# Two `up` steps in a row, and residual, shared down and loads dealt behind them, in the opening of a mixture-of-experts stage

## The chip, the cores and the metric

The kernel runs on one core of a Trainium2 chip. The metric is the device time of one execution in microseconds (us). Timed runs give a median; a separate, profiled execution gives the rows of the trace, in us from the start of its span.

## What is computed

One layer over 256 tokens of 1024 channels, in float32: a token mixer (a convolution branch, a gated recurrence and a sparse attention, gated and projected), a normalisation, and a mixture of experts with another normalisation. The change lies in the last part:

```python
scores = jax.nn.sigmoid((xb @ router_w).astype(jnp.float32))
_, sel = lax.top_k(scores + router_b.astype(jnp.float32), TOPK_EXPERTS)
w = jnp.take_along_axis(scores, sel, axis=-1)
w = w / jnp.sum(w, axis=-1, keepdims=True) * ROUTE_SCALE
gates = jnp.sum(jax.nn.one_hot(sel, N_EXPERTS, dtype=jnp.float32) * w[..., None], axis=1)
a, u = jnp.split(jnp.einsum('td,edf->tef', xb, w_gu), 2, axis=-1)
h = jax.nn.silu(a) * u * gates[..., None].astype(xb.dtype)
routed = jnp.einsum('tef,efd->td', h, w_dn)
a_s, u_s = jnp.split(xb @ ws_gu, 2, axis=-1)
return routed + (jax.nn.silu(a_s) * u_s) @ ws_dn
```

There are 32 experts, of which each token takes 4, and a shared expert that takes every token. The residual `ALPHA * h` is added ahead of the last normalisation. Each expert has 2 MB of `up` weights (`w_expert_gu`, 1024 x 512) and 1 MB of `down` weights (`w_expert_dn`, 256 x 1024), 96 MB in all.

## The kernel before

Each engine has a program of its own, written out by hand, and waits on semaphores; nothing reorders it.

**Experts and pairs.** The 32 experts are worked on in 16 pairs (`NPAIR`). Every expert has 32 places for tokens of each of the two blocks of 128 tokens. Eight `gather` steps (`gather`, matmuls of L1665) multiply the tokens, split into a high and a low part, by one-hot matrices, which sorts them by expert; step n fills two PSUM banks, and ScalarE and VectorE copy one each to `xT` (`take_xT`). The first four steps fill the part of the lists on which pairs 0 to 3 draw, the later four the rest. `gather_taken(n)` lets TensorE wait for both copies of step n. POOL copies the tokens of a pair from `xT` to `xw` (L585), with two buffers, and counts `s_xw` up by 4 a pair.

**A pair on TensorE.** `up(p, ks)` (L1705) multiplies the tokens of pair p by its `up` weights, in eight steps k of two matmuls each; steps 0 to 3 and 4 to 7 are the halves of `up`, and the end of each half counts `s_gh` up. It sums in bank 2 + p % 2. ScalarE's `silu_up(p)` (L797) and VectorE's `hidden(p)` (L1289) make the hidden values; `turn_hidden(p)` (L1713) transposes them, ScalarE copies the transpose (`take_hidT`, L803), and `down(p)` (L1727) multiplies by the `down` weights into banks 0 and 1, one half of the columns at a time, each half counting `s_dn` up. Behind each half ScalarE (`y_high`, L822) and VectorE (`y_low`, L1314) take two results each. On both engines these four stand ahead of the `silu_up` and `hidden` of the next pair. Behind every second pair `add_all` (L1688) brings the outputs back to token order. In the loop over pairs, one quarter of `up(p + 1)` stands ahead of `turn_hidden(p)`, one behind it, then `down(p)`, then the second half of `up(p + 1)`.

**The opening.** Two other tasks lie among the first pairs: `add_residual(b)` (L1635), which starts the sums of a token block in banks 4 to 7, and `shared_down(b)` (L1734), which adds the shared expert to them. Block 0 of both comes ahead of the first `up`. Before the change, block 1 of both lies between the two halves of `up(0)`, and `up(1)` is dealt in pieces among `gather(4)` to `gather(7)`, its second half behind `down(0)`.

**Weights and places.** The weights of experts come in units of 1 MB. `JOBS` lists the halves of `up` and the `down` in the order of use, two units a job, so job i is units 2i and 2i + 1: job 0 and 1 are the halves of `up(0)`, 2 the first half of `up(1)`, 3 `down(0)`, 4 the second half of `up(1)`, 5 the first half of `up(2)`, 6 `down(1)`, 7 the second half of `up(2)`, and so on. There are places for 16 units, eight jobs, in the ring and in the pool; job i goes where job i - 8 was:

```python
                elif u % 2 == 0:
                    units_free(sp, *JOBS[u // 2 - NJOB])
                load_unit(u)
```

SP issues all these loads (L450 `up`, L453 `down`) in one order, given by the tuple at L469, and `units_free` lets it wait for the step of TensorE that frees the place. So SP stands still at the first unit whose place is not free, and all units behind it in the tuple stand with it. Unit 14 is special: its place holds the shared expert's `down` weights, and it waits for `s_sdn`, the end of `shared_down(1)`. Units 16 and 17 wait for the first half of `up(0)`, 18 and 19 for the second, 20 and 21 for the first half of `up(1)`, 22 and 23 for `down(0)`, 24 and 25 for the second half of `up(1)`, 26 and 27 for the first half of `up(2)`, 28 and 29 for `down(1)`.

Of the kernel before, what the change touches and what calls it, by code (L numbers as in the profile page):

```python
# [32 lines left out]
P = 128  # L33
# [4 lines left out]
KD = D // P  # L38
# [16 lines left out]
NPAIR = NE // 2  # L55
# [17 lines left out]
def build(nc, x, ln_in_g, ln_in_b, w_in, b_in, conv_dw, conv_b, conv_ln_g, conv_ln_b, w_conv_proj,  # L73
# [8 lines left out]
    with ctx:  # L82
# [110 lines left out]
        hid_s = h[:, 0, 2 * SEQ:4 * SEQ].rearrange("p (f t) -> p f t", f=2)  # L193
# [55 lines left out]
        def banks(a, n=1):  # L249
            return ps[:, a:a + n, :].rearrange("p b n -> p (b n)")  # L250
# [184 lines left out]
        def _(sp):  # L435
# [19 lines left out]
            for n, (src, k, w) in enumerate(stream):  # L455
# [10 lines left out]
                if n >= WSLOTS:  # L466
                    sp.wait_ge(s_turn, free_at[n - WSLOTS])
                sp.dma_start(slot(n, k, w), src).then_inc(s_w[n % WSLOTS], 16)
            for u in (*range(4, 12), 15, 12, 13, 16, 17, 14, *range(18, 6 * NPAIR)):  # L469
                if u < NUNIT:  # L470
                    if u == 15:
                        sp.wait_ge(s_turn, free_at[15])
                    elif u == 14:
                        sp.wait_ge(s_sdn, 1)
                    elif u % 2 == 0:
                        sp.wait_ge(s_turn, free_at[16 + (u - 4) // 2])
# [3 lines that stand above are left out]
# [872 lines left out]
        def _(pe):  # L1352
            T = nc.tensor
# [276 lines left out]
            def add_residual(b):  # L1630
                pe.wait_ge(s_ir, 1)
                pe.wait_ge(s_hl, b + 1)
                for half in range(2):
                    for m, part_ in enumerate((h_high[b], h_low[b])):
                        T.matmul(banks(4 + 2 * b + half), ident_r[:, :], dealt(part_[:, :])[:, half * HP:(half + 1) * HP, :],  # L1635
                                 start=(m == 0), stop=False)
# [21 lines left out]
            def gather(n):  # L1658

                b = n // 2 % TB  # L1660
                pe.wait_ge(s_oh, n // 2 + 1)
                for k in range(4):
                    c = slice((4 * (n % 2) + k) * P, (4 * (n % 2) + k + 1) * P)
                    for m, part_ in enumerate((h_high[b], h_low[b])):
                        ins = T.matmul(banks(gather_bank(n), 2)[:, k * SEQ:(k + 1) * SEQ], part_[:, c], one_hot[:, b, :],  # L1665
                                       start=(m == 0), stop=(m == 1))
                ins.then_inc(s_xp, 1)
# [30 lines left out]
            def up(p, ks):  # L1698
                bk = 2 + p % 2
                for k in ks:  # L1700
                    if k % 4 == 0:
                        units_arrived(pe, "up", p, k // 4)
                    for e in range(2):
                        w = unit("up", p, k // 4, e).rearrange("p (k n) -> p k n", k=KD // 2)
                        ins = T.matmul(banks(bk)[e * HP:(e + 1) * HP, :], xw[p % 2][:, k, e * HP:(e + 1) * HP], w[:, k % 4, :],  # L1705
                                       start=(k == 0), stop=(k == KD - 1))
                    if k % 4 == 3:
                        ins.then_inc(s_gh, 1)
# [19 lines left out]
                                               start=(f == 0), stop=(f == 1))  # L1728
                    ins.then_inc(s_dn, 1)

            def shared_down(b):
                for half in range(2):
                    for f in range(2):
                        ins = T.matmul(banks(4 + 2 * b + half), hid_s[:, f, b * P:(b + 1) * P],  # L1734
                                       w_sdn[:, f, half * 512:(half + 1) * 512], start=False, stop=False)
                return ins

            add_residual(0)
# [8 lines left out]
            pe.wait_ge(s_sh, 1)  # L1747
            arrived(pe, I_SDN)
            w_sdn = slot(I_SDN, 2, D)
            shared_down(0)  # L1750
            gather_taken(3)
            pe.wait_ge(s_xw, 4)
            up(0, range(0, 4))
            add_residual(1)
            shared_down(1).then_inc(s_sdn, 1)
            up(0, range(4, KD))
            for p in range(NPAIR):
                if p == 0:
                    gather(4)
                elif p % 2 == 0:  # L1760
                    add_all(p // 2 - 1)
                if p + 1 < NPAIR:
                    pe.wait_ge(s_xw, 4 * p + 8)
                    if p % 2:
                        pe.wait_ge(s_si, p // 2 + 1)
                    up(p + 1, range(0, 2))
                if p == 0:
                    gather_taken(4)
                    gather(5)
                turn_hidden(p)  # L1770
                if p % 2 == 0:
                    find_slot_info(p // 2)
                if p == 0:
                    up(1, range(2, 3))
                    gather_taken(5)
                    gather(6)
                    up(1, range(3, 4))
                    gather_taken(6)
                    gather(7)
                    gather_taken(7)  # L1780
                elif p + 1 < NPAIR:
                    up(p + 1, range(2, 4))
                down(p)
                if p + 1 < NPAIR:
                    up(p + 1, range(4, KD))
            add_all(NQUAD - 1)
            with pe.If(over(pe)):
# [67 lines left out]
```

## Time and profile before

| what | value |
| --- | --- |
| median of 3 timed runs | 586.84 us (586.75 to 587.05) |
| profiled execution | 587.86 us |
| its span | 585.9 us |
| mean granted clock of TensorE | 0.992 |
| TensorE busy | 561.6 us (96%) |
| VectorE, ScalarE, POOL busy | 281.8, 148.3, 47.8 us |
| read from HBM | 152.73 MB, 264 GB/s over the span |

The span runs from the first to the last instruction; the profiled execution's own time is 1.96 us longer. The stage of the experts takes the last 230 us. There TensorE and the transfers are both busy nearly throughout, so neither share says which of them sets the end; that is read from who waits for whom, and from the rate of the transfers slice by slice.

### The profile page before, as it was taken

The numbers are of one execution on the slowest core, as the hardware profiler recorded it, in microseconds if no ns is written. First come the engines' busy times: TensorE is split into PE (matmuls) and PEld (weight loads), VectorE is DVE, ScalarE is ACT, GpSimd is POOL, SyncE is SP. The second block draws the span as 40 slices with busy tenths as digits, with TensorE's granted clock in tenths as the row PEclk, the third lists the DMA queues.
The fourth block names the chain that finished last, engine by engine and source line by source line (L and its number), as shares of the span: only waits on it lengthen the run. The fifth ranks groups of instructions, "written<-read, shape, count | busy, mean of one in ns | idle before, by whom it ended". The sixth has DMA issues, their size and how long they took to land.

```text
span 585.9 us, 7946 instructions
## 1 busy us (share of the span) xinstructions
PE 561.6 (96%) x3156; PEld 355.7 (61%) x3156; DVE 281.8 (48%) x574; ACT 148.3 (25%) x268; POOL 47.8 (8%) x103
## 2 busy tenths in 40 slices
PE   9999999999999999999999999999999999988783
PEld 7888888856888898888854783423323233232221
DVE  3236998869887831221123674343323433222226
ACT  5211112671412220000001220332222322222224
POOL 3111000000001000120001102001101011010000
PEclk9999999999999999999999999999999999999898
DMA  9998844134400049189054854899999999999991
GB/s 271 385 389 294 304 171 170 63 143 144 144 2 2 1 148 368 58 277 378 1 222 188 322 201 160 309 406 422 420 421 419 421 420 423 421 419 422 421 381 74
DMA packets 39718, 155.38 MB, mean 265 GB/s; under 512 B 3482, under 2 KB 5776, under 8 KB 27392
## 3 DMA queue, kind: packets, MB, share of 16 engines
q1 hardware_dynamic: 37232, 147.88, 65.0%
q0 software_dynamic: 1744, 5.68, 2.7%
q10 hardware_dynamic: 704, 1.29, 0.7%
q8 instruction: 26, 0.43, 0.3%
q14 instruction: 12, 0.10, 0.0%
HBM read 152.73 MB, written 2.11 MB: 264 GB/s over the span
## 4 chain that ended last, share of the span: by engine, by line
PE 78%; DMA 8%; DVE 7%; SPq 4%; ACT 2%; issue 1%; DVEq 0%; ACTq 0%
PE ps L1371 36%; PE ps L1705 17%; PE ps L1727 8%; DMA ring<-in_w_expert_gu 5%; PE ps L1379 5%; DMA ring<-in_w_in 3%; PE ps L1688 2%; PE ps L1616 2%; SPq L450 1%; PE ps L1524 1%; PE ps L1734 1%; PE ps L1665 1%; SPq L453 1%; PE ps L1495 1%; PE ps L1713 1%
## 5 line engine op out<-in xcount | busy, mean ns | idle before, releaser
L1371 PE MATMUL ps<-hT,ring 128*128 128x256 f32 x864 | 192.6, 380 | 1.7 <-DMA ring<-in_w_in 1.4
L1371 PEld LDWEIGHTS ps<-hT,ring 128*128 128x128 f32 x864 | 162.8, 190 | 25.1 <-issue 3.3
L1705 PE MATMUL ps<-ring,hT 128*64 128x512 f32 x368 | 87.3, 610 | 5.1 <-DMA ring<-in_w_expert_gu 3.7
L1314 DVE SCALAR_TENSOR_TENSOR y_low<-ps,pool,y_high 64x512 fp32r<-64x512 f32 x32 | 24.0, 750 | 75.3 <-ACT y_high L822 73.3
L1705 PEld LDWEIGHTS ps<-ring,hT 128*64 128x64 f32 x368 | 24.1, 138 | 55.1 <-issue 43.8
L1727 PE MATMUL ps<-ring,consts 128*32 128x512 f32 x416 | 47.3, 595 | 2.8 <-DMA ring<-in_w_expert_dn 1.4
L1007 DVE SCALAR_TENSOR_TENSOR pool<-pool 128x256 f32<-128x256 f32 x120 | 47.8, 477 | 0.3
L1371 PE MATMUL ps<-pool,ring 128*128 128x256 f32 x192 | 45.4, 379 | 0.0
L1115 DVE SCALAR_TENSOR_TENSOR pool<-pool,ps 128x256 f32<-128x256 f32 x16 | 6.7, 421 | 68.9 <-ACT pool L750 68.9
L1371 PEld LDWEIGHTS ps<-pool,ring 128*128 128x128 f32 x192 | 36.5, 190 | 5.0
L585 POOL COPY hT<-pool 128x256 f32 x64 | 24.4, 426 | 182.4 <-PE ps L1705 161.3
L822 ACT ACTIVATE y_high<-ps,pool 64x512 fp32r<-64x512 f32 x32 | 21.8, 682 | 57.7 <-PE ps L1727 57.7
L1705 PE MATMUL ps<-pool,hT 128*64 128x512 f32 x144 | 33.5, 600 | 2.7 <-POOL hT L585 1.4
L1727 PEld LDWEIGHTS ps<-ring,consts 128*32 128x32 f32 x416 | 12.6, 109 | 35.2 <-issue 30.2
L750 ACT ACTIVATE pool<-ps,params 128x256 f32<-128x256 f32 x24 | 11.3, 472 | 81.5 <-PE ps L1371 81.5
L1289 DVE TENSOR_TENSOR pool<-pool,ps 128x256 f32<-128x256 f32 x16 | 10.0, 624 | 41.5 <-ACT pool L797 41.5
L1379 PE MATMUL ps<-ring,pool 128*128 128x512 f32 x64 | 27.8, 592 | 0.0
L1314 DVE SCALAR_TENSOR_TENSOR h_low<-ps,pool,h_high 64x512 fp32r<-64x512 f32 x32 | 24.0, 750 | 1.0
L1705 PEld LDWEIGHTS ps<-pool,hT 128*64 128x64 f32 x144 | 9.4, 136 | 22.4 <-issue 17.2
L822 ACT ACTIVATE h_high<-ps,pool 64x512 fp32r<-64x512 f32 x32 | 21.8, 682 | 0.8
L1379 PEld LDWEIGHTS ps<-ring,pool 128*128 128x128 f32 x64 | 12.1, 190 | 14.4 <-issue 14.3
L797 ACT ACTIVATE pool<-ps 128x256 f32<-128x256 f32 x16 | 6.2, 385 | 55.0 <-PE ps L1705 55.0
(300 smaller groups left out, 563.7 us busy)
## 6 DMA issues: line engine op xcount, KB each, us to landing
ring<-in_w_expert_gu SPq DMA_DIRECT2D x46, 1024.0 KB, 18.0
ring<-in_w_in SPq DMA_DIRECT2D x14, 2048.0 KB, 13.1
ring<-in_w_expert_dn SPq DMA_DIRECT2D x26, 1024.0 KB, 22.4
pool<-in_w_expert_gu SPq DMA_DIRECT2D x18, 1024.0 KB, 12.8
pool<-in_w_expert_dn SPq DMA_DIRECT2D x6, 1024.0 KB, 19.0
ring<-in_w_out SPq DMA_DIRECT2D x2, 2048.0 KB, 13.8
ring<-in_w_att_proj SPq DMA_DIRECT2D x1, 2048.0 KB, 8.4
ring<-in_w_conv_proj SPq DMA_DIRECT2D x1, 2048.0 KB, 7.7
```

The costliest lines, as they stand in the source:

```text
L585: pool_e.tensor_copy(xw[p % 2][:, :, c:c + CAP], xT[:, :, b * LIST:(b + 1) * LIST][:, :, bass.ds(first_places[b][e], CAP)]).then_inc(s_xw, 1)
L750: nc.scalar.activation(gate_tmp[:, n % 2, :], banks(t % 2)[:, 0:SEQ], ACT.Tanh, scale=0.5, bias=col(B_GATE + 8 * BRANCH[br][0] + m)).then_ ...
L822: nc.scalar.activation(y_high[b][rows, half * 512:(half + 1) * 512], banks(half)[rows, :], ACT.Copy, scale=slot_info[rows, p // 2 % 2, b, ...
L1007: ins = V.scalar_tensor_tensor(conv[:, c, :], src, dw[:, c, k:k + 1], conv[:, c, :], ALU.mult, ALU.add)
L1289: V.tensor_tensor(hid.rearrange("s (f p) -> s p f", f=2), silu_e.rearrange("s (p f) -> s p f", f=2), banks(2 + p % 2)[:, F_E:2 * F_E].rear ...
L1314: V.scalar_tensor_tensor(y_low[b][rows, c], banks(half)[rows, :], slot_info[rows, quad % 2, b, 0:1], y_high[b][rows, c].bitcast(F32), ALU. ...
L1371: ins = T.matmul(dst, w[:, k, c0:c0 + m], src[:, k, :], start=(k == 0), stop=(k == nk - 1))
L1379: ins = T.matmul(dst, src[:, k, b * P:(b + 1) * P], w[:, k, c0:c0 + n], start=(k == 0), stop=(k == nk - 1))
L1616: ins = T.matmul(banks(6 + g)[:, f * SEQ + b * P:f * SEQ + (b + 1) * P], w[:, k, (2 * g + f) * P:(2 * g + f + 1) * P], hT[:, k, b * P:(b + ...
L1688: ins = T.matmul(banks(4 + 2 * b + half), token_of[b][:, :], part_[:, half * 512:(half + 1) * 512], start=False, stop=(last and m == 1))
L1705: ins = T.matmul(banks(bk)[e * HP:(e + 1) * HP, :], xw[p % 2][:, k, e * HP:(e + 1) * HP], w[:, k % 4, :], start=(k == 0), stop=(k == KD - 1))
L1727: ins = T.matmul(banks(half)[lo:lo + CAP, :], hidT[:, c:c + CAP], w[:, f, half * 512:(half + 1) * 512], start=(f == 0), stop=(f == 1))
```

## The change

In the opening, both halves of `up(0)` and both halves of `up(1)` now stand in one row, directly behind the first four gathers and `shared_down(0)`. The residual and the shared `down` of block 1 move behind them: the residual between `gather(4)` and `gather(5)`, the shared `down` in two halves ahead of `gather(6)` and of `gather(7)`. `down(0)` follows behind `gather(7)` as before, but no second half of `up(1)` is left to follow it. In SP's tuple units 18 to 21, 24 and 25 move ahead of unit 14, and 22 and 23 behind it.

```diff
--- before.py
+++ after.py
@@ -466,7 +466,7 @@
                 if n >= WSLOTS:
                     sp.wait_ge(s_turn, free_at[n - WSLOTS])
                 sp.dma_start(slot(n, k, w), src).then_inc(s_w[n % WSLOTS], 16)
-            for u in (*range(4, 12), 15, 12, 13, 16, 17, 14, *range(18, 6 * NPAIR)):
+            for u in (*range(4, 12), 15, 12, 13, *range(16, 22), 24, 25, 14, 22, 23, *range(26, 6 * NPAIR)):
                 if u < NUNIT:
                     if u == 15:
                         sp.wait_ge(s_turn, free_at[15])
@@ -1728,11 +1728,10 @@
                                                start=(f == 0), stop=(f == 1))
                     ins.then_inc(s_dn, 1)
 
-            def shared_down(b):
-                for half in range(2):
-                    for f in range(2):
-                        ins = T.matmul(banks(4 + 2 * b + half), hid_s[:, f, b * P:(b + 1) * P],
-                                       w_sdn[:, f, half * 512:(half + 1) * 512], start=False, stop=False)
+            def shared_down(b, half):
+                for f in range(2):
+                    ins = T.matmul(banks(4 + 2 * b + half), hid_s[:, f, b * P:(b + 1) * P],
+                                   w_sdn[:, f, half * 512:(half + 1) * 512], start=False, stop=False)
                 return ins
 
             add_residual(0)
@@ -1747,19 +1746,20 @@
             pe.wait_ge(s_sh, 1)
             arrived(pe, I_SDN)
             w_sdn = slot(I_SDN, 2, D)
-            shared_down(0)
+            shared_down(0, 0)
+            shared_down(0, 1)
             gather_taken(3)
             pe.wait_ge(s_xw, 4)
-            up(0, range(0, 4))
-            add_residual(1)
-            shared_down(1).then_inc(s_sdn, 1)
-            up(0, range(4, KD))
+            up(0, range(0, KD))
+            pe.wait_ge(s_xw, 8)
+            up(1, range(0, KD))
             for p in range(NPAIR):
                 if p == 0:
                     gather(4)
+                    add_residual(1)
                 elif p % 2 == 0:
                     add_all(p // 2 - 1)
-                if p + 1 < NPAIR:
+                if 1 < p + 1 < NPAIR:
                     pe.wait_ge(s_xw, 4 * p + 8)
                     if p % 2:
                         pe.wait_ge(s_si, p // 2 + 1)
@@ -1771,17 +1771,17 @@
                 if p % 2 == 0:
                     find_slot_info(p // 2)
                 if p == 0:
-                    up(1, range(2, 3))
+                    shared_down(1, 0)
                     gather_taken(5)
                     gather(6)
-                    up(1, range(3, 4))
+                    shared_down(1, 1).then_inc(s_sdn, 1)
                     gather_taken(6)
                     gather(7)
                     gather_taken(7)
                 elif p + 1 < NPAIR:
                     up(p + 1, range(2, 4))
                 down(p)
-                if p + 1 < NPAIR:
+                if 1 < p + 1 < NPAIR:
                     up(p + 1, range(4, KD))
             add_all(NQUAD - 1)
             with pe.If(over(pe)):
```

How the instructions move is shown at three places. First, TensorE from the end of the fourth gather (L1665) on: `ring,h` is the shared `down`, `pool,hT` the `up` of pair 0, `ring,hT` that of pair 1.

```order
 L1665 MATMUL ps<-one_hot,h_low_53 128x256
-L1734 MATMUL ps<-ring,h 128x512 x4
-L1705 MATMUL ps<-pool,hT 64x512 x8
+L1733 MATMUL ps<-ring,h 128x512 x4
+L1705 MATMUL ps<-pool,hT 64x512 x16
+L1705 MATMUL ps<-ring,hT 64x512 x16
+L1665 MATMUL ps<-one_hot,h_high_50 128x256
+L1665 MATMUL ps<-one_hot,h_low_52 128x256
```

Behind the shared `down` of block 0 there stood half an `up`; now two whole ones stand there, and then `gather(4)`.

Second, TensorE from `down(0)` (L1727) to `turn_hidden(1)` (L1713) and the second quarter of `up(2)`.

```order
 L1727 MATMUL ps<-ring,consts 32x512 x16
-L1705 MATMUL ps<-ring,hT 64x512 x12
+L1705 MATMUL ps<-ring,hT 64x512 x4
 L1713 MATMUL ps<-consts,pool 128x128 x2
 L1705 MATMUL ps<-ring,hT 64x512 x4
```

Between the two steps lay half of `up(1)` and a quarter of `up(2)`; only the quarter is left.

Third, SP's loads from behind units 16 and 17 on to the place where units 24 and 25 stood. `expert_up_half_done` is the wait for a half of `up`, `expert_down_ready` that for a `down`, `shared_down_ready` that of unit 14.

```order
-L450 DMA ring<-in_w_expert_gu 128x2048 [waits shared_down_ready]
 L453 DMA pool<-in_w_expert_dn 128x2048 [waits expert_up_half_done]
 L453 DMA pool<-in_w_expert_dn 128x2048
 L450 DMA ring<-in_w_expert_gu 128x2048 [waits expert_up_half_done]
 L450 DMA ring<-in_w_expert_gu 128x2048
+L453 DMA ring<-in_w_expert_dn 128x2048 [waits expert_up_half_done]
+L453 DMA ring<-in_w_expert_dn 128x2048
+L450 DMA ring<-in_w_expert_gu 128x2048 [waits shared_down_ready]
 L450 DMA ring<-in_w_expert_gu 128x2048 [waits expert_down_ready]
 L450 DMA ring<-in_w_expert_gu 128x2048
-L453 DMA ring<-in_w_expert_dn 128x2048 [waits expert_up_half_done]
-L453 DMA ring<-in_w_expert_dn 128x2048
```

Unit 14 and its wait leave the place behind units 16 and 17 and stand behind 18 to 21, 24 and 25; units 22 and 23, with the wait for `down(0)`, stand last.

## Rows read from the trace of the kernel before

**Rows 1.** The page: granted clock and transfer rate in 40 slices of 14.65 us.

```profile
PEclk9999999999999999999999999999999999999898
...
GB/s 271 385 389 294 304 171 170 63 143 144 144 2 2 1 148 368 58 277 378 1 222 188 322 201 160 309 406 422 420 421 419 421 420 423 421 419 422 421 381 74
```

**Rows 2.** TensorE's waits from 340 us to the end: us in total, times, longest.

```profile
PE ps L1705 <- DMA ring<-in_w_expert_gu: 3.7, 2, 2.4
PE ps L1705 <- POOL hT L585: 2.8, 2, 1.4
PE ps L1727 <- DMA ring<-in_w_expert_dn: 1.4, 2, 0.7
PE ps L1705 <- DMA pool<-in_w_expert_gu: 1.3, 1, 1.3
```

**Rows 3.** TensorE in order of time, 505 to 566: start, length, idle before.

```profile
549.91 5.18 PE L1705 MATMUL ps<-ring,hT 128*64 128x512 f32 x16 [2.36 <-DMA ring<-in_w_expert_gu]
```

**Rows 4.** Windows of 5 us: engines' busy time, then PEclk, DMA share, GB/s.

```profile
375.00:380.00 5.00, 4.17 (x38) 2.08 (x40) 0.75 (x2) 1.21 (x2) 0.00 (x0) 1.00 0.70 241
...
385.00:390.00 5.00, 5.00 (x32) 1.38 (x32) 0.62 (x1) 0.37 (x1) 1.16 (x4) 1.00 1.01 426
```

**Rows 5.** The chain of waits, 350 to 392: start, length, piece.

```profile
354.73 3.58 PE ps L1705 x16
358.31 2.24 PE ps L1635 x4
360.55 3.44 PE ps L1734 x8
...
367.57 1.14 PE ps L1665 x8
...
371.72 0.22 PE ps L1713 x2
371.94 0.24 PE ps L1679 x16
...
375.34 1.16 PE ps L1665 x8
...
377.32 3.64 PE ps L1727 x32
380.96 5.30 PE ps L1705 x24
386.26 0.37 PE ps L1713 x2
386.63 1.87 PE ps L1705 x8
```

**Rows 6.** SP's issues in order of time, 357 to 390: start, length.

```profile
358.36 0.80 SPq L450 DMA_DIRECT2D pool<-in_w_expert_gu  x2
...
388.54 0.80 SPq L450 DMA_DIRECT2D ring<-in_w_expert_gu  x2
```

**Rows 7.** SP's issues in order of time, 380 to 383.

```profile
381.01 1.41 SPq L450 DMA_DIRECT2D ring<-in_w_expert_gu  x2
```

**Rows 8.** VectorE in order of time, 374 to 393.

```profile
382.51 0.76 DVE L1314 SCALAR_TENSOR_TENSOR h_low<-ps,pool,h_high 64x512 fp32r<-64x512 f32 x1
385.00 0.62 DVE L1289 TENSOR_TENSOR pool<-pool,ps 128x256 f32<-128x256 f32 x1 [1.74 <-ACT pool L797]
```

**Rows 9.** Median us to landing, issues of 357-360, 367-369, 380-381.5, 388-390.

```profile
pool<-in_w_expert_gu SPq DMA_DIRECT2D x2, 1024.0 KB, 6.2
...
pool<-in_w_expert_dn SPq DMA_DIRECT2D x2, 1024.0 KB, 5.9
...
ring<-in_w_expert_gu SPq DMA_DIRECT2D x2, 1024.0 KB, 6.7
...
ring<-in_w_expert_gu SPq DMA_DIRECT2D x2, 1024.0 KB, 9.1
```

**Rows 10.** Windows of 1 us: engines' busy time, then PEclk, DMA share, GB/s.

```profile
550.00:551.00 1.00, 1.00 (x4) 0.38 (x6) 0.00 (x0) 0.00 (x0) 0.00 (x0) 0.50 1.01 418
```

## The prediction

> **What bounds the kernel now.** I read the transfer rate over the span first, because the change moves loads. From the 28th of the 40 slices to the 38th the core takes in 419 to 423 GB/s without a pause; in the 21st to the 26th, from 293 us on, it swings between 160 and 322 [rows 1]. So the expert stage opens with transfers that come in pieces and ends with transfers that never stop. Next, who waits in that end: TensorE waits for four kinds of releasers that belong to the weights, 3.7 + 2.8 + 1.4 + 1.3 = 9.2 us together [rows 2]. The 2.8 is put down to POOL's copies of `xw`; those copies are for a later pair, so the units of `up` arrived last there. The longest such wait is 2.36 us, at 549.91 [rows 3], and no work is left over behind it that TensorE could have done. While transfers never pause, a load that starts x earlier lets every later one land x earlier, and the end moves by x, as long as x stays below the 9.2 us that TensorE has to give.
>
> So the question is one of position: how far the queue has come when the unbroken flow begins. It begins late. In 375 to 380 us the engines moved 241 GB/s, in 385 to 390 us 426 [rows 4]: about 375 us the queue had run dry, since the next load waits for a half of `up` that the order of the program puts late.
>
> **The change, part by part.** Units 16 to 95 are loads of 1 MB each, and each pair of them needs one stretch of PE work to free its place. The order in the program after `shared_down(0)`, with durations from the chain [rows 5]:
>
> *Up in one row.* The first half of `up(0)` starts at 354.73 as before. Four halves of 3.58 end at 354.73 + 4 x 3.58 = 369.05. Each frees two units: 16 and 17 go out at 358.36 as before [rows 6], 18 and 19 at 361.9 (before, unit 14 and its wait for `shared_down(1)`, which ended at 363.99, stood in front of them in SP's queue, and their half of `up` ended at 367.57), then 20 and 21 at 365.5, 24 and 25 at 369.1. Two units at 421 GB/s take 4.98 us (2 x 1.0486 MB), so releases 3.6 apart keep the queue full until about 380. That is the gain of this part: the dry stretch about 375 is closed. Neither `xw` of pair 1, nor its weights, nor bank 3 is late here: POOL copied that `xw` right behind pair 0's, the loads went out long ahead, and the fourth gather has been taken.
>
> *What is dealt behind it.* `gather(4)` 1.14, `add_residual(1)` 2.24, `gather(5)` 1.14, the transposes of the hidden and the slot sums 0.22 + 0.24, one half of `shared_down(1)` 3.44 / 2 = 1.72, `gather(6)` 1.14, the other half 1.72: 369.05 + 9.56 = 378.61. Each gather is followed by work of 1.7 to 2.2 us that covers its two copies, save the last, where copies and wait stay as they are: 375.34 to 377.32 before, 1.98, so `down(0)` starts at 380.59 in place of 377.32 [rows 5]. The work is the same, so I cost it at nothing; its place is what counts. Unit 14 now goes out at 378.7, at the edge of the queue's running dry. Units 22 and 23 wait for `down(0)`: 380.59 + 3.64 = 384.23, so 384.3 in place of 381.01 [rows 7]. That is a new dry stretch.
>
> *A wait that is added.* Before, half an `up` and a quarter, 5.30 us, lay between `down(0)` and the next `turn_hidden`; now only the quarter does, 1.87 [rows 5]. `hidden(1)` stands on VectorE behind the four `y_low` of pair 0. The last of these ended at 382.51 + 0.76 = 383.27, 5.95 behind the start of `down(0)`, and `hidden` takes 0.62 [rows 8]. So `turn_hidden(1)` cannot start before 380.59 + 5.95 + 0.62, about 387.2, while TensorE is there at 384.23 + 1.87 = 386.10: a wait of 1.1 us that was not there. Behind it stand the second quarter of `up(2)` (0.37 + 1.87, so 389.45), and behind that on SP units 26 and 27: out at 389.5 in place of 388.54 [rows 6].
>
> *The sum.* From units 26 and 27 on the order of loads is that of before, and the same units lie ahead of them. What counts is when this pair lands. Before, it went out at 388.54 into a full queue and took 9.1 us in the middle of the two. In the changed kernel it meets a queue that is nearly dry. The nearest row is that of units 22 and 23 before, which went out while the unit before them was still under way: 6.7. The others are pairs into an empty queue, 6.2 and 5.9 [rows 9]. With 6.7 the pair lands 388.54 + 9.1 - (389.5 + 6.7) = 1.44 earlier; with 6.2 and 5.9 it would be 1.94 and 2.24, but units 22 and 23, out at 384.3, are not through before 392, and two more take 4.98, which leaves some 2.0. I take 6.7, since the new pair too goes out ahead of the landing of the unit before it, and take off 0.1 for the hand-overs between the nine moved pieces, which I added up without any: 1.3 us. The lower end is a wait at `turn_hidden(1)` longer by one `y_low`, 0.76 [rows 8]: 0.6 us.
>
> Behind that the flow must not break again. Units 28 and 29 wait for `down(1)`, which ends near 393.1, while the pair ahead of them lands near 397; a later pair takes TensorE at least 2 x 3.58 + 3.64 + 0.37 = 11.2 us, every second one some more, and frees six units, which take 14.9 to load, so the queue only fills up. The 1.1 us that TensorE loses are taken from its 9.2.
>
> The profiled execution took 587.86 us for a span of 585.9, 1.02 above the median of the runs, 586.84. The sum gives it 586.5, and the median 585.5.
>
> **A rule against it.** In this trace the granted clock fell once between the start and the last matmul: after the wait of 2.36 us, to 0.50 of full speed, 1.2 of 2.4 GHz [rows 3, 10]. The six waits for weights ahead of that one, 9.2 - 2.4 = 6.8 us in all, brought no fall [rows 1, 2]. The Trainium skill ("TensorE: Matmul & The Clock Gate", section "What's actually happening") says that the slow clock is the default, and that it is recent activity which lifts it. By that rule a change that puts a wait of 1.1 us some six microseconds behind one of 0.8 courts the half clock; the trace agrees with the rule at 549, and speaks against a fall from waits of this size.
>
> **The rivals.**
>
> *The gap is closed cleanly.* If unit 26 starts as into an empty queue, the gain is 1.8 to 2.1: 584.7 to 585.0. For it: two of the three pairs that I can read. Against: the two ahead are still landing. Chance 0.17.
>
> *The dry time only moves.* The queue no longer dries about 375, but does at 380, 384 and 389, as unit 14 and `down(0)` come 14.7 and 3.3 us later. If the three restarts cost as much as those before, nothing is left: 586.5 to 586.9. For it: there is hardly any slack at 380, and 0.5 us more on any of the moved pieces goes straight into the gap at 389. Chance 0.18.
>
> *Half clock.* The two waits about 380 and 386 drop TensorE's clock for a stretch as at 549. There 16 matmuls of `up` took 5.18 in place of 3.58 [rows 3, 5], 1.6 more. Units 26 and 27 then go out 1.6 later, and the gain of 1.3 becomes a loss of 0.3: 587.1. Chance 0.08.
>
> *TensorE is the bound after all.* If less than 1.1 of the 9.2 us is really a wait for weights, the wait at `turn_hidden(1)` is not given back: 586.84 + 1.1 = 587.9, and up to 588.2 if the last gather's copies add to it. For it: 9.2 us is little in a stage of 230, and the trace infers what ended a wait. Against: seven waits [rows 2], the longest of them ended by a load [rows 3]. Chance 0.05.
>
> **How the numbers follow.** The forecast, a gain of 0.9 to 1.7, has a chance of 0.50, with a range of its own from 585.1 to 585.9; 0.02 is left for what I have not thought of. The bound for faster, 0.2% or 1.2 us (about what a measurement of this kernel can tell from no change), cuts through the forecast: three quarters of it lie beyond, 0.38, and with the clean gap 0.55. Within 0.2% are the rest of the forecast 0.12, the dry time that only moves 0.18, the half clock 0.08 and a part of the bound by TensorE, together 0.40. Slower is 0.05. The range from 584.7 to 587.0 takes in the clean gap, the forecast, and no gain at all.
>
> **What would show it.** In the changed kernel's profile: issues of SP near 358.4, 361.9, 365.5, 369.1, then 378.7, 384.3 and 389.5; a rate over 400 GB/s from 361 to 380, with short dips near 380, 385 and 390; a wait of about 1.1 us at a transpose of the hidden near 386; TensorE's waits for weights after 507 smaller by about the sum of that wait and the gain; the half clock no more than once before the end. I am wrong if `down(0)` starts later than 381.2, if the wait near 386 is missing or twice as long, if the clock falls near 390, or if the loads are earlier and the end is not.

## The result, and the profile after

The changed kernel takes 584.45 us, the median of 6 runs (584.06 to 585.67), beside 586.88 for 6 runs of the kernel before on the same chip: a ratio of 0.9958, with an interval of 0.9947 to 0.9968. It is 2.43 us faster; the prediction was 585.5, in a range that began at 584.7. The profiled execution took 584.06 us for a span of 582.3.

The page has the clock and the rate in 40 slices, here of 14.56 us:

```profile
PEclk9999999999999999999999999999999999999998
...
GB/s 280 386 389 294 308 168 164 73 144 145 144 3 2 1 144 351 83 256 381 23 179 192 329 200 164 428 335 422 422 422 420 420 420 422 421 420 422 422 401 75
```

The 26th slice, 364 to 379 us, moved at 428 GB/s in place of 309, the 27th fell to 335, and from the 28th on the flow is unbroken as before [rows 1]. The granted clock has its first low slice at the very end, behind the last matmul.

The chain of waits from the first `up` to `down(1)` answers to [rows 5] (start, length, piece):

```profile
354.32 13.88 PE ps L1705 x64
368.21 1.14 PE ps L1665 x8
369.35 2.02 PE ps L1635 x4
371.36 0.95 PE ps L1665 x8
372.31 0.22 PE ps L1713 x2
372.53 0.24 PE ps L1679 x16
372.77 1.91 PE ps L1733 x4
374.68 0.94 PE ps L1665 x8
375.63 1.72 PE ps L1733 x4
377.34 0.96 PE ps L1665 x8
...
379.12 3.67 PE ps L1727 x32
...
385.09 0.61 DVE pool L1289
...
385.75 0.44 PE ps L1713 x2
386.19 1.87 PE ps L1705 x8
```

Four halves of `up` in a row take 13.88, not 4 x 3.58 = 14.32; the residual takes 2.02 and not 2.24; of the four gathers (L1665) the first, behind `up`, takes 1.14 as before, the others 0.94 to 0.96. The halves of the shared `down` take 1.91 and 1.72, not 1.72 each, and from `gather(7)` to `down(0)` it is 1.78, not 1.98. Between `down(0)` and `turn_hidden(1)` (L1713) VectorE's `hidden` (L1289) ends last.

SP's issues in order of time (start, length) answer to [rows 6, 7]:

```profile
357.95 0.80 SPq L450 DMA_DIRECT2D pool<-in_w_expert_gu  x2
361.38 0.80 SPq L453 DMA_DIRECT2D pool<-in_w_expert_dn  x2
364.82 0.80 SPq L450 DMA_DIRECT2D ring<-in_w_expert_gu  x2
368.25 0.81 SPq L453 DMA_DIRECT2D ring<-in_w_expert_dn  x2
377.38 0.33 SPq L450 DMA_DIRECT2D ring<-in_w_expert_gu  x1
382.81 0.80 SPq L450 DMA_DIRECT2D ring<-in_w_expert_gu  x2
388.10 0.80 SPq L450 DMA_DIRECT2D ring<-in_w_expert_gu  x2
```

The first of these is 0.41 us earlier than before for reasons ahead of the change. So I count from it. The forecast had the others 3.5, 7.1, 10.7, 20.3, 25.9 and 31.1 us behind it; measured are 3.43, 6.87, 10.30, 19.43, 24.86 and 30.15. Unit 14 comes 0.9 earlier than forecast, units 22 and 23 and units 26 and 27 1.0 earlier.

Median us from issue to landing, of the issues of 382.5 to 383.5 and of 387.9 to 388.9, beside [rows 9]:

```profile
ring<-in_w_expert_gu SPq DMA_DIRECT2D x2, 1024.0 KB, 5.9
...
ring<-in_w_expert_gu SPq DMA_DIRECT2D x2, 1024.0 KB, 6.2
```

Units 26 and 27 landed with 6.2, where I took 6.7. Windows of the changed kernel (busy time of PE, PEld, DVE, ACT, POOL, then PEclk, DMA share, GB/s), the last one from the first `up` to `turn_hidden(1)`:

```profile
375.00:380.00 5.00, 4.17 (x27) 2.49 (x29) 1.39 (x2) 1.17 (x2) 0.00 (x0) 1.00 1.03 429
380.00:385.00 5.00, 4.62 (x36) 1.24 (x28) 2.94 (x4) 3.11 (x5) 0.00 (x0) 1.00 0.64 202
385.00:390.00 5.00, 4.25 (x30) 1.36 (x34) 0.66 (x2) 0.37 (x1) 0.00 (x0) 1.00 1.05 410
...
354.25:385.75 31.50, 29.54 (x168) 12.77 (x167) 12.10 (x25) 6.21 (x11) 5.08 (x12) 1.00 0.80 317
```

The dry stretch about 375, 241 GB/s [rows 4], is closed; the new one stands at 380 to 385, 202 GB/s. TensorE in order of time shows the two waits around it:

```profile
379.12 3.64 PE L1727 MATMUL ps<-ring,consts 128*32 128x512 f32 x32 [0.83 <-ACT pool L791]
...
385.75 0.44 PE L1713 MATMUL ps<-consts,pool 128*128 128x128 f32 x2 [1.12 <-DVE pool L1289]
```

The wait that the change adds is 1.12 us, as predicted. TensorE's waits from 340 us to the end, beside [rows 2]:

```profile
PE ps L1705 <- DMA ring<-in_w_expert_gu: 3.9, 3, 1.3
PE ps L1713 <- DVE pool L1289: 2.2, 2, 1.1
PE ps L1705 <- POOL hT L585: 1.4, 1, 1.4
PE ps L1705 <- DMA pool<-in_w_expert_gu: 1.3, 1, 1.3
PE ps L1727 <- DMA ring<-in_w_expert_dn: 1.0, 2, 0.7
```

For weights it waits 3.9 + 1.4 + 1.3 + 1.0 = 7.6 us in place of 9.2, and no single wait exceeds 1.4.

### The profile page after: what moved, and what is told of

It is laid out like the page before. It is cut to its first block, busy times and chain, and to the rows that moved or that the text cites. A ratio compares the mean times of both kernels' runs of the same rounds, so it can differ in the third digit from the quotient of the medians.

```text
span 582.3 us, 7946 instructions
## 1 busy us (share of the span) xinstructions
PE 558.8 (96%) x3156; PEld 355.6 (61%) x3156; DVE 281.4 (48%) x574; ACT 148.3 (25%) x268; POOL 47.8 (8%) x103
## 4 chain that ended last, share of the span: by engine, by line
PE 71%; SPq 10%; DMA 8%; DVE 7%; ACT 2%; issue 1%; DVEq 0%; ACTq 0%
PE ps L1371 36%; PE ps L1705 13%; PE ps L1727 6%; SPq L450 6%; PE ps L1379 5%; DMA ring<-in_w_expert_gu 5%; SPq L453 3%; DMA ring<-in_w_in 3%; PE ps L1616 2%; PE ps L1688 1%; PE ps L1524 1%; PE ps L1733 1%; PE ps L1665 1%; PE ps L1495 1%; ACT pool L696 1%
## 5 line engine op out<-in xcount | busy, mean ns | idle before, releaser
L1705 PE MATMUL ps<-ring,hT 128*64 128x512 f32 x368 | 85.1, 600 | 3.9 <-DMA ring<-in_w_expert_gu 3.9
L1727 PE MATMUL ps<-ring,consts 128*32 128x512 f32 x416 | 47.3, 595 | 2.3 <-DMA ring<-in_w_expert_dn 1.0
L1727 PEld LDWEIGHTS ps<-ring,consts 128*32 128x32 f32 x416 | 12.6, 109 | 34.8 <-issue 28.7
L1289 DVE TENSOR_TENSOR pool<-pool,ps 128x256 f32<-128x256 f32 x16 | 10.0, 624 | 32.7 <-ACT pool L797 32.7
L514 POOL TENSOR_TENSOR small<-small 128x2 f32<-128x2 f32 (+1 forms) x3 | 4.0, 1344 | 188.8 <-DVE small L867 188.8
```

The lines of the kernel that those rows point to most:

```text
L1727: ins = T.matmul(banks(half)[lo:lo + CAP, :], hidT[:, c:c + CAP], w[:, f, half * 512:(half + 1) * 512], start=(f == 0), stop=(f == 1))
```

## The experiments

**Theory 1** is that of the prediction: the end is set by how far the queue of loads has come when the unbroken flow begins, so only what moves an early issue moves the end. **Theory 2**, the rival, is that TensorE's own time sets it: the change gains because TensorE does the same matmuls in less time. Each ratio is against runs of the kernel before beside it (587.01, 587.24, 587.29 and 587.20 us in the four sets), with its interval.

**Each half of the change alone.** `e1_old_loads` has the new order on TensorE and the loads in the order of before; `e2_old_order` is the kernel before with the loads in the new order.

```diff
# e1, from the changed kernel
-for u in (*range(4, 12), 15, 12, 13, *range(16, 22), 24, 25, 14, 22, 23, *range(26, 6 * NPAIR)):
+for u in (*range(4, 12), 15, 12, 13, 16, 17, 14, *range(18, 6 * NPAIR)):
# e2, from the kernel before: the same line the other way round
```

> The changed kernel with SP's loads in the order of before: unit 14 and its wait for shared_down(1) again ahead of units 18 to 25. TensorE's order is that of the change. Theory 1 (the end is set by how far the queue of loads has come when it begins to flow without a pause): behind units 16 and 17 the queue is dry from about 365 until unit 14 goes out at 377.4, and units 22 and 23 end near 401 in place of 390, so 11 us later than in the changed kernel: about 595.5. Theory 2 (the gain is TensorE's own time, which got shorter by fewer changes from one kind of matmul to another): TensorE's order is the same, so 584.5.

> The kernel before with the loads in the order of the change: units 18 to 21, 24 and 25, then 14, 22 and 23. TensorE's order is that of before. Theory 1: units 24 and 25 wait for the second half of up(1), which stands behind down(0) and ends near 384.5, and 14, 22 and 23 stand behind them although their places are free; the nine units behind 16 and 17 end near 398.7 in place of 392.7: 6 us later than before, about 592.9. Theory 2: as before, 586.9. If the order of loads is good by itself: under 586.9.

`e1` takes 596.64, ratio 1.0162 [1.0146, 1.0177]; `e2` 593.72, 1.0119 [1.0103, 1.0135]. In `e1` TensorE runs the stretch as in the changed kernel: `up(0)` starts at 354.47 and `turn_hidden(1)` at 385.96, beside 354.25 and 385.75. Yet the end is 12 us later. Its windows, columns as above:

```profile
365.00:370.00 5.00, 5.00 (x26) 2.17 (x23) 0.40 (x1) 0.40 (x1) 1.39 (x4) 1.00 0.00 0
370.00:375.00 5.00, 5.00 (x37) 3.02 (x36) 1.97 (x7) 1.14 (x3) 0.07 (x1) 1.00 0.00 0
375.00:380.00 5.00, 4.17 (x28) 2.68 (x30) 1.38 (x2) 1.17 (x2) 0.00 (x0) 1.00 0.24 56
```

Behind units 16 and 17, SP waits for unit 14's place until 377.59, and nothing moves for ten microseconds. Theory 2 cannot make 12 us of that. Both halves are slower alone, so the order of the work and that of the loads gain only together.

**The place of unit 14.** `e3_unit14_behind` puts it behind units 22 and 23, so those two no longer find it in the queue ahead of them.

```diff
-… 24, 25, 14, 22, 23, *range(26, …
+… 24, 25, 22, 23, 14, *range(26, …
```

> The changed kernel with unit 14 moved behind units 22 and 23 on SP, nothing else. Theory 1: unit 14 no longer fills the time from 380 to 382.2, in which the queue now moves it, and comes later by its own 2.5 us; all behind it are 2.1 to 2.4 later: 586.6 to 586.8. Theory 2: TensorE's order is the same and unit 14 is not needed before 391, so 584.5.

586.12, ratio 0.9984 [0.9975, 0.9993]: 1.5 us of the gain is lost (0.9984 against 0.9958); the time is half a us under the 586.6 to 586.8 that I expected. An issue at 377.4 into the queue's last bytes is worth most of what the change gives.

**Time of TensorE added early, and late.** These four kernels add matmuls whose sums nobody reads: `e4` and `e10` ahead of `down(0)`, where they push units 22 to 27 back, `e5` and `e9` ahead of a quarter of `up(7)`, where TensorE later waits for weights anyway.

```diff
+for _ in range(5):     # e4, for p == 0 (in e10: 2)
+    T.matmul(banks(0)[:, 0:SEQ], ident, iota_t, start=True, stop=True)
 down(p)
...
+if p == 6:
+    for _ in range(5):     # e5 (in e9: 2)
+        T.matmul(banks(3)[:, 0:SEQ], ident, iota_t, start=True, stop=True)
 up(p + 1, range(0, 2))
```

> The changed kernel with five matmuls more (128x256, whose sums nobody reads) directly ahead of down(0), 1.1 us. Theory 1: units 22 and 23, 26 and 27 go out 1.1 later into a dry queue, and the end is 1.1 later: 585.5. Theory 2: TensorE has 1.1 us more work: 585.5. A third, that the waits ahead of the end swallow it: 584.5. To be read with the same five matmuls placed late.

> The changed kernel with the same five matmuls, 1.1 us, directly ahead of up(7) (p = 6), where the queue of loads flows without a pause. Theory 1: TensorE has some 9 us to give behind this place, and the queue is full, so nothing moves: 584.5, within 0.2. Theory 2: 585.5.

> The changed kernel with two matmuls more ahead of up(7). The five took 2.4 us in the trace, 0.24 for each of ten passes, so these two take 0.95. Theory 1 (the queue of loads sets the end): 584.5, in runs with and without a fall of the clock as often as in the changed kernel. Theory 2 (TensorE's time): 585.4. Theory 3 (added work late makes a half-clock stretch likelier, as the two groups of times with the five matmuls, 584.3 to 585.9 and 586.7 to 587.2, might say): again two groups, the upper one 2.5 above.

> The changed kernel with the same two matmuls, 0.95 us, directly ahead of down(0). Theory 1: units 22, 23, 26 and 27 go out 0.95 later and the end is 0.95 later, 585.4; the five early ones, 2.4 us, made 3.0. Theory 2: 585.4 as well, and the same as the two placed late. If only the pairs behind a limit count: 584.5.

The five matmuls took 2.40 us, not the 1.1 that I expected: each stands in the trace as two, of 0.24 in the mean. `e4` takes 587.73, ratio 1.0015 [1.0002, 1.0029]. Six of its runs took 586.69 to 587.73 at a mean granted clock of 0.995 to 0.996, the other five 589.26 to 589.64 at 0.992 to 0.993. The median of the six, 587.5, is 3.0 above the changed kernel, for a delay of 2.40; why it is more than the delay stays open. With two matmuls the sizes are cleaner. TensorE of `e10` in order of time:

```profile
379.37 1.10 PE L1782 MATMUL ps<-consts 128*128 128x256 f32 x4 [0.87 <-DVE pool L1268]
380.40 3.64 PE L1727 MATMUL ps<-ring,consts 128*32 128x512 f32 x32
```

Counted from the first issue (358.16 here, 357.95 in the changed kernel), `down(0)` starts 1.07 later, and the kernel takes 585.51, ratio 0.9965 [0.9951, 0.9979], 1.06 more than the changed one. The same two late (`e9`, 0.96 us in its trace) leave 584.45, ratio 0.9946 [0.9933, 0.9960]: nothing. So one microsecond early is one at the end, and one microsecond late is free. `e5`, with five late, is not clean: 586.9, ratio 0.9984 [0.9972, 0.9995], but 4 of its 12 runs took 584.3 to 585.9 (mean granted clock 0.995 to 0.996) and 8 took 586.7 to 587.2 (0.993). I come back to it below.

**Where the extra microsecond of the issues comes from.** `e11_broken_row` deals the residual of block 1 singly behind the four halves of `up`: the same matmuls, with five more changes from one kind to another.

```diff
-up(0, range(0, KD))
+up(0, range(0, 4))
+add_residual(1, (0,))
+up(0, range(4, KD))
+add_residual(1, (1,))
...
-    add_residual(1)
```

The same is done to `up(1)`, with the parts 2 and 3; the second parameter of `add_residual`, which picks the parts, is left out here.

> The changed kernel with the four matmuls of add_residual(1) dealt one by one between the halves of up(0) and up(1) and behind them, in place of one row between gather(4) and gather(5). The matmuls are the same. If a change from one kind of matmul to another costs some 0.1 us, TensorE needs 0.5 to 0.7 us more from up(0) to turn_hidden(1), its waits left out (29.55 in the changed kernel); if not, 29.55 again. On top comes a wait of some 0.7 for the copies of gather(4), which the residual covered. The end: 585.6 to 585.9 with the cost of a change of kind, 585.2 without it.

586.55, ratio 0.9985 [0.9976, 0.9994]. The chain of `e11` from the second piece on:

```profile
354.35 3.58 PE ps L1707 x16
357.93 0.72 PE ps L1637
358.65 3.58 PE ps L1707 x16
```

A matmul of the residual that stands alone between two `up` takes 0.72; in a row of four it takes 2.02 / 4 = 0.5, and a half of `up` takes 3.58 again, not 13.88 / 4 = 3.47. The windows from the first `up` to `turn_hidden(1)`, of before, with PE's busy time in the second place:

```profile
354.66:386.19 31.53, 30.70 (x167) 12.49 (x167) 12.12 (x25) 6.18 (x11) 5.06 (x12) 1.00 0.76 280
```

and of `e11`:

```profile
354.28:387.94 33.66, 30.88 (x167) 12.51 (x167) 12.09 (x25) 6.19 (x11) 5.07 (x12) 1.00 0.77 297
```

Before has 30.70, the changed kernel 29.54, `e11` 30.88, for the same matmuls (167 records, 168 with one that the other traces miss). Five more changes of kind cost 30.88 - 29.54 = 1.34; I had expected 0.5 to 0.7 for all. The rest of its 2.1 us is a wait of 0.8 behind `gather(4)`, whose copies the residual no longer covers. `down(0)` starts 2.16 later, counted from the first issue, and the end is 2.10 later: here too the loss is early, and goes to the end.

This is not one price for every change of kind. The window has 15 such changes before, 12 in the changed kernel and 17 in `e11`, so three fewer gave 1.16 and five more cost 1.34. The rows say which of them cost: a gather takes 0.94 to 0.96 behind the residual or the shared `down`, but 1.14 behind `up`, and the residual 2.02 behind a gather, but 2.24 behind `up`. In the timeline `up` is marked `128*64`, `down` and the slot sums `128*32`, and all the others `128*128`. Counted as changes of this mark, there are 13 before, 6 in the changed kernel and 12 in `e11`: seven fewer gave 1.16, 0.17 each. Six more cost 1.34; 0.24 of that lies in `gather(5)`, which starts behind the wait (1.19, not 0.95), so 1.10 is left, 0.18 each. No run separates the mark from the operands that change with it.

**What the new dry stretch costs.** `e6_half_ahead` puts half of `up(2)`, not a quarter, ahead of `turn_hidden(1)`; `e7_up2_ahead` puts the first half of `up(2)` ahead of `gather(7)`, the second behind `down(0)`, and the loads further forward; `e8_change_again` is the changed kernel once more; `e12_all_covered` is `e6` with `shared_down(1)` dealt in three, so that work stands behind the last gather too.

```diff
# e6 and e12
-up(p + 1, range(0, 2))
+up(p + 1, range(0, 4 if p == 1 else 2))
...
-elif p + 1 < NPAIR:
+elif 2 < p + 1 < NPAIR:
# e12 alone, ahead of gather(6), of gather(7), and behind gather(7); the helper's new parameter is left out
-shared_down(1, 0)
+shared_down(1, 0, (0,))
-shared_down(1, 1).then_inc(s_sdn, 1)
+shared_down(1, 0, (1,))
+shared_down(1, 1).then_inc(s_sdn, 1)
# e7, the loads alone; the moves of up(2) are left out
-… 24, 25, 14, 22, 23, *range(26, 6 * NPAIR)):
+… 24, 25, 14, 26, 27, 22, 23, 30, 31, 28, 29, *range(32, 6 * NPAIR)):
```

> The changed kernel with the whole first half of up(2) ahead of turn_hidden(1), in place of one quarter ahead and one behind. The wait of 1.1 us at turn_hidden(1) has 1.9 us of work laid over it, and units 26 and 27 go out at about 386.5 in place of 388.1. Theory 1: only the dip in the queue at 390 goes, 0.3 to 0.6: 583.9 to 584.2. Theory 2 (TensorE's time): the wait of 1.1 goes, and some 0.6 of wait for the copy of the hidden comes in its place: about 584.0. A rival for which the wait at turn_hidden(1) goes to the end in full: 583.3.

> The changed kernel with the first half of up(2) ahead of gather(7), behind the second half of shared_down(1), the second half of up(2) behind down(0), and the loads behind unit 14 in the order 26, 27, 22, 23, 30, 31, 28, 29. Theory 1: units 26 and 27 go out near 380.4, just as the queue would run dry, so the dry stretch of 2.5 us at 382 and the dip at 390 shrink to about 0.7 in all: 1.6 to 2.1 earlier, 582.4 to 582.9. Theory 2: the waits of 0.8 at gather(7) and 1.1 at turn_hidden(1) partly go: 583.5 to 584. If the order of loads were of no account: 584.5.

> The changed kernel once more, beside the runs of this call on the same chip, so that differences of less than one us are taken there: a ratio of 0.9958 to the kernel before, if nothing differs between chips; the granted clock of its runs 0.995 with a half-clock stretch missing, 0.992 with one.

> The kernel with the first half of up(2) ahead of turn_hidden(1), and shared_down(1) dealt anew: one quarter ahead of gather(6), one ahead of gather(7), the half behind gather(7), so that the copies of the last gather are covered too. down(0) starts 0.9 earlier, units 22 and 23 go out at 382.0 in place of 382.9, unit 14 at 378.3 in place of 377.5. Theory 1: 0.6 to 0.9 earlier than with the half of up(2) ahead alone: 582.9 to 583.2. Theory 2 (TensorE's time): the wait of 0.8 goes, 583.0. A rival, that the releases of TensorE behind 400 us set the pace, as with up(2) ahead of gather(7): 583.8.

`e8` takes 584.54, ratio 0.9951 [0.9932, 0.9969]. `e6` takes 583.80, 0.9934 [0.9917, 0.9951]: the wait of 1.12 is gone, and one of 0.51 stands ahead of `down(1)` in its place. By the medians it is 0.74 faster than `e8`, though the intervals overlap. `e7` missed the 582.4 to 582.9 that theory 1 expected of it: 584.01, 0.9946 [0.9927, 0.9966]. Two windows of `e7`:

```profile
380.00:385.00 5.00, 4.17 (x34) 1.96 (x34) 0.69 (x1) 0.59 (x1) 0.00 (x0) 1.00 0.97 351
...
400.00:405.00 5.00, 5.00 (x54) 1.64 (x56) 0.65 (x3) 1.05 (x2) 0.00 (x0) 1.00 0.93 346
```

The dry stretch at 380 is mostly closed, 351 GB/s in place of 202, and a later one opens at 400, because SP's issues there come at 402.36, beside 401.64 in the changed kernel. From 385 to 390, too, it moves less, 374 GB/s in place of 410. So most of what was gained was given back within 20 us. `e12` closes less of the first stretch than `e7`, and opens none at 400:

```profile
380.00:385.00 5.00, 5.00 (x36) 1.39 (x28) 3.61 (x5) 3.12 (x5) 0.00 (x0) 1.00 0.88 310
...
400.00:405.00 5.00, 5.00 (x40) 1.42 (x35) 2.23 (x3) 2.73 (x4) 0.00 (x0) 1.00 1.02 426
```

TensorE is busy throughout the first of these windows. `e12` takes 582.85 (582.33 to 585.01), ratio 0.9933 [0.9914, 0.9951]; `e9`, beside it and equal to the changed kernel in time, took 584.45. Four of its six runs, 582.33 to 582.91, lie below every run of the changed kernel (583.87 to 585.96 with `e8`); the other two took 585.0, at a mean granted clock of 0.992.

**The two groups of the late delay.** If five late matmuls cost 2 us in most runs, as in `e5`, theory 2 may have a case after all. `e13` repeats `e5`, `e14` puts them ahead of `up(5)`, `e15` has eight ahead of `up(7)`; their sums too are read by nobody.

```diff
-    if p == 6:
+    if p == 4:     # e14
...
-        for _ in range(5):
+        for _ in range(8):     # e15
```

> The five late matmuls (2.4 us ahead of up(7)) once more. Theory 1 (queue of loads): 584.5 in every run without a half-clock stretch; runs in an upper group show a lower mean clock (0.993), and a profile of one of them shows the stretch. Theory 2 (TensorE's time): 586.9 in most runs whatever the clock.

> The same five matmuls ahead of up(5) in place of up(7). Theory 1: 584.5, if the releases of TensorE at 430 are still early enough for the queue; the upper group comes or not with the clock. Theory 2: 586.9.

> Eight matmuls, 3.8 us, ahead of up(7). Theory 1: TensorE's waits for weights behind this place are 7.6 us in the changed kernel, so 3.8 still fit in: 584.5. Theory 2: 588.3. If the slack in the queue of releases is shorter than the sum of the waits says: something between.

`e13` takes 585.6, ratio 0.9978 [0.9968, 0.9987]; `e14` 587.03, 0.9990 [0.9978, 1.0002]; `e15` 586.65, 0.9981 [0.9970, 0.9993]. All three have two groups: `e15` 584.45 to 585.36 in 3 runs with a mean granted clock of 0.996, and 586.53 to 587.25 in 7, about 0.993; `e13` has 4 runs of 10 in the upper group, `e14` 8 of 10. With five matmuls the upper group lies where theory 2 wants it, at 586.9; eight tell the two apart. Theory 2 wanted 588.3 for `e15`; no run comes near it, and with 3.8 us of added work the lower group still lies within the runs of the changed kernel, 584.06 to 585.67. The profiled execution of `e15` is of the upper group. In order of time its TensorE has

```profile
562.56 5.35 PE L1705 MATMUL ps<-ring,hT 128*64 128x512 f32 x16 [2.79 <-DMA ring<-in_w_expert_gu]
```

where the changed kernel has

```profile
561.29 3.65 PE L1705 MATMUL ps<-ring,hT 128*64 128x512 f32 x16 [1.30 <-DMA ring<-in_w_expert_gu]
```

and the window of `e15` behind that wait is at half clock:

```profile
564.00:565.00 1.00, 1.00 (x4) 0.24 (x2) 0.00 (x0) 0.00 (x0) 0.00 (x0) 0.50 1.01 414
```

So in that execution the last load of `up` lands 1.27 later, though from 400 to 562 us the transfers moved at 421 GB/s in both. The same 16 matmuls then run 1.7 longer behind a wait of 2.79 than behind one of 1.30, much as they did before [rows 3, 10]. The upper group of `e4` has the same picture in its profiled execution: a wait of 2.25, then 5.35. `e5`, `e13` and `e14` were profiled in their lower groups, so for them it is not shown. Why the load lands later, and why most runs of three of these kernels are in the upper group while `e9` has none, stays open.

## Why the prediction was wrong

The time came out 0.25 us below the range. Its steps in order:

- *The dry stretch about 375 is closed:* right. The four early issues lie 3.43 to 3.44 apart, and the rate stays at 423 to 429 GB/s until 380. `e1` and `e2` show that each half of the change alone does the opposite.
- *"The work is the same, so I cost it at nothing":* this step failed. Each length that I added up was that of a piece between two pieces of another kind, and held the price of the change from one to the other. In the new order many of the costly ones are gone: TensorE's busy time in the stretch fell from 30.70 to 29.54, 1.16 us, and breaking the row in `e11` takes 1.34 back. So `down(0)` started at 379.12, not 380.59. Of these 1.47, 0.41 is the earlier start of everything and 1.06 shorter pieces: 0.44 in the row of `up`, 0.22 in the residual, 0.39 in `gather(4)` to `gather(6)` and 0.20 from `gather(7)` to `down(0)`, less 0.19 in the shared `down`. The 0.1 for hand-overs, which I took off the gain, had the wrong sign.
- *The pair of units 26 and 27 lands with 6.7:* mis-sized, 6.2. Of the three pairs in [rows 9] I took the dearest; the others, 6.2 and 5.9, were nearer.
- *The wait at `turn_hidden(1)`:* right, 1.12 us, ended by VectorE's `hidden`.
- *What follows for the end:* with the right terms the pair lands (388.54 + 9.1) - (388.10 + 6.2) = 3.34 earlier than before, less 0.41 for the earlier start: 2.93, beside 1.44 in the forecast. Of the difference 0.99 comes from the earlier issue and 0.5 from the landing. By units 30 and 31, issued at 395.69 and landed 12.5 later before, and 395.25 and 10.1 now, it is 2.84 - 0.41 = 2.43, which is what the runs gained, to the hundredth by chance. Where the half microsecond between the two goes was not found.
- *The wait is paid out of TensorE's waits for weights:* right, but not by the size named. They fell from 9.2 to 7.6, by 1.6; wait and forecast gain, 1.1 + 1.3, would be 2.4, as the time that the pieces lost was not in the sum. `e9` and `e10` show the rule behind it: `down(0)` 1.07 later moves the end by 1.06, and the same matmuls late move it by nothing. The two profiled executions, 3.6 us apart in span, add up so: 1.6 of waits, 1.16 of shorter pieces, 1.6 of matmuls at half clock in the one of before [rows 3, 5] and 0.41 of the earlier start, less 1.1 for the new wait, are 3.7.
- *The rivals.* The clean gap named 584.7 to 585.0, closest to the result, for half the reason: the pair did land as into an empty queue, but that is worth 0.5 us here, not the larger part. The dry time did move, to 382, without costing what it had cost at 375. The bound by TensorE fell with `e1`, with `e9` beside `e10`, and with `e15`.
- *No half clock near 386:* right. The granted clock stays at full speed, 2.4 GHz, through the waits of 0.83 and 1.12 us; in `e15` it falls to 0.50, 1.2 GHz, behind the wait of 2.79. The Trainium skill ("TensorE: Matmul & The Clock Gate", section "What's actually happening") has the slow clock as the default that recent activity lifts. The trace of `e15` agrees with it behind its long wait. But waits of about one microsecond are not safe everywhere: in the profiled execution of `e10` the clock fell to 0.50 near the end, behind waits of 1.12 and 0.69, and `down(15)` took 1.70 longer:

```profile
568.37 5.34 PE L1727 MATMUL ps<-ring,consts 128*32 128x512 f32 x32 [0.69 <-DMA ring<-in_w_expert_dn]
```

- *The lower end of the sum:* it was given as 0.6, is 1.3 - 0.76 = 0.54, and the forecast began at 0.9 all the same. Nothing in the result hangs on it.

## What to carry to other kernels

Where loads run without a pause to the end, look for the last place at which the queue runs dry, and count in microseconds of issue at that place: here 1.07 and 2.16 us there were 1.06 and 2.10 at the end. Work moved to the far side of it can be free while TensorE still waits for weights there: 0.96 us of it was. With 2.4 and 3.8 us the lower groups stayed within 1.5 us of the changed kernel's median, but most runs of three kernels out of four lost 2 to 3 us, for a reason not found. The order of the work and that of the loads must move together, since a queue that waits for one place holds back every load behind it (12 us in `e1`). When pieces are moved next to others of their own kind, don't add up their old lengths: measure one of them alone, in a row, and between two others.

## What was not expected of the hardware

- TensorE loses time where one kind of matmul follows another, with no wait shown in the profile: it lies inside the busy time. By the counting above it is 0.17 to 0.18 us for a change between matmuls that the timeline marks differently (`128*128`, `128*64`, `128*32`); between a gather and the residual, both `128*128`, the rows show no such loss.
- A pair of 1 MB loads into a drained or nearly drained queue landed after 5.9 to 6.7 us (the median of the two), pairs issued into a flowing one, up to 396 us, after 7.4 to 12.5.
- The half clock is not confined to the end. The profiled execution of `e3` has it about 30 us, behind a wait of 2.15 for a load; in the changed kernel that wait is 0.96, and the same 32 matmuls take 7.14:

```profile
27.17 8.83 PE L1371 MATMUL ps<-hT,ring 128*128 128x256 f32 x32 [2.15 <-DMA ring<-in_w_in]
```

A window of 1 us within it:

```profile
29.00:30.00 1.00, 1.00 (x4) 0.82 (x3) 0.00 (x0) 0.54 (x1) 0.52 (x2) 0.50 1.06 387
```

There the first issue of the expert stage came at 360.55, 2.6 us later than in the changed kernel, and the execution took 588.5 beside a median of 586.12. So one profile of this kernel can stand over 2 us off its median without any of the change's doing.
